# Regrouping a spread-and-gate stage by token thirds, and reordering the long attention steps of a hybrid decoder kernel

## The diff under test

In the stage, one part is now one kind of factor for one third of the tokens and all four tiles (12 parts in the order bonus, root, gate, attention norm), each in four PSUM banks by turns with the other four. VectorE works third by third, the bonus into a buffer of its own, and the bonus's parts wait only for the row factors and not for the square root. In attention ScalarE moves all columns of the turned weights in one instruction, where VectorE moved those from 512 on. From step 16 on VectorE takes the maxima of step + 1 before the merge of step, TensorE makes the scores of step + 2 before the turns of step, ScalarE makes the probabilities of step + 1 before it moves the weights of step, and most pieces of the samples' values move from behind the product to in front of it. Lines of the stage that go are left out here (they stand in the kernel above), as are the renamed events.

```diff
@@ -437,6 +438,10 @@
...
+
+        def third_of(j):
+
+            return slice(j * CH, (j + 1) * CH)
...
@@ -1038,10 +1043,10 @@
             def probs(step):
                 s, n = step % 2, (step // HP + 1) * P
-                if step >= FIRST:
-                    act.wait_ge(*ev.at("o_done", step - 1))
-                elif step >= 2:
+                if step >= 2:
                     act.wait_ge(*ev.at("w_trans_lo", step - 1))
+                if step >= FIRST + 2:
+                    act.wait_ge(*ev.at("w_trans_hi", step - 1 - FIRST))
                 for m in range(2):
                     act.wait_ge(*ev.at("neg_max", 2 * step + m + 1))
                     b = score_at(step, m)
@@ -1063,18 +1068,20 @@
             probs(0)
             for step in range(STEPS):
                 qi, s = step // HP, step % 2
-                if step + 1 < FIRST:
-                    probs(step + 1)
-                act.wait_ge(*ev.at("w_trans_lo", step + 1))
-                lo = min(4, qi + 1) * P
-                sc.activation(wT[s][:, 0:lo], PS[:, 4, 0:lo], ACT.Copy).then_inc(ev["w_lo_moved"], 1)
-                if FIRST <= step + 1 < STEPS:
+                if step + 1 < FIRST or FIRST <= step < STEPS - 1:
                     probs(step + 1)
                 if step == STEPS - 2:
                     act.wait_ge(*ev.at("cum_back0", 16))
                     act.wait_ge(*ev.at("gate_saved0", 8 * GT))
                     act.wait_ge(*ev.at("gate_saved1", 8 * GT))
                     decays(0)
+                act.wait_ge(*ev.at("w_trans_lo", step + 1))
+                if step >= FIRST:
+                    act.wait_ge(*ev.at("w_trans_hi", step + 1 - FIRST))
+                n = (qi + 1) * P
+                sc.activation(wT[s][:, 0:n], PSf[:, 4 * 512:4 * 512 + n], ACT.Copy).then_inc(ev["w_moved"], 1)
+                if step + 1 == FIRST:
+                    probs(step + 1)
                 act.wait_ge(*ev.at("o_done", step + 1))
                 sc.activation(Q[:, step % HP, qi * P:(qi + 1) * P], PS[:, 6, 0:P], ACT.Copy)
                 if step and step % HP == 0:
@@ -1147,13 +1154,15 @@
             sc.activation(Rf[:, 0, :], Rf[:, 0, :], ACT.Sqrt).then_inc(ev["y_root"], 1)
             act.wait_ge(*ev.at("o_inverse", 2 * HP))
             sc.activation(rmix, rmix, ACT.Sqrt).then_inc(ev["o_root"], 1)
...
+            for j in range(NCH):
+                b = third_of(j)
+                act.wait_ge(*ev.at("y_used", 2 * NCH + j + 1))
+                sc.activation(YA[0][:, :, b], CUM[:, :, b], ACT.Copy).then_inc(ev["ya_high"], 1)
             act.wait_ge(*ev.at("wkv_stored", 16))
...
+            for j in range(NCH):
+                b = third_of(j)
+                act.wait_ge(*ev.at("yb_full", j + 1))
+                sc.activation(YB[0][:, :, b], ybonus[:, :, b], ACT.Copy).then_inc(ev["yb_high"], 1)
             split(0, AT_MERGE)
@@ -1486,6 +1495,8 @@
             for step in range(STEPS):
                 qi, s = step // HP, step % 2
                 n = (qi + 1) * P
+                if FIRST <= step < STEPS - 1:
+                    maxima(step + 1)
                 dve.wait_ge(*ev.at("probs_made", 2 * step + 2))
                 inv = small[:, 28 + 2 * s:30 + 2 * s]
                 in_turn(v.reciprocal(inv, small[:, 18 + 4 * s:20 + 4 * s]))
@@ -1494,12 +1505,9 @@
                 in_turn(v.tensor_scalar(p2, p2, inv[:, 1:2], None, ALU.mult))
                 p1 = pr[:, s, 0, 0:n]
                 in_turn(v.scalar_tensor_tensor(p1, p1, inv[:, 0:1], p2, ALU.mult, ALU.subtract).then_inc(ev["w_ready"], 1))
-                if qi >= 4:
-                    dve.wait_ge(*ev.at("w_trans_hi", step + 1 - 4 * HP))
-                    in_turn(v.tensor_copy(wT[s][:, 512:n], PS[:, 5, 0:n - 512]).then_inc(ev["w_hi_moved"], 1))
                 if step + 2 < FIRST:
                     maxima(step + 2)
-                if FIRST <= step + 1 < STEPS:
+                if step + 1 == FIRST:
                     maxima(step + 1)
                 if step < 3:
                     sample_softmax(step)
@@ -1659,33 +1667,54 @@
...
+            def spread_at(part):
+
...
+                return PS[:, part % 2 * HP:part % 2 * HP + HP, 0:CH]
+
+            def ya_low(j):
+
+                b = third_of(j)
+                dve.wait_ge(*ev.at("ya_high", j + 1))
+                in_turn(v.tensor_tensor(YA[1][:, :, b], CUM[:, :, b], YA[0][:, :, b].bitcast(F32), ALU.subtract)
+                        .then_inc(ev["ya_split"], 1))
+
+            def yb_low(j):
+
+                b = third_of(j)
+                dve.wait_ge(*ev.at("yb_high", j + 1))
+                in_turn(v.tensor_tensor(YB[1][:, :, b], ybonus[:, :, b], YB[0][:, :, b].bitcast(F32), ALU.subtract)
...
+
+            for j in range(NCH):
+                b, bonus = third_of(j), spread_at(j)
+                in_turn(v.tensor_tensor(ybonus[:, :, b], Vf[:, :, b], bonus, ALU.mult).then_inc(ev["y_used"], 1))
+            for j in range(NCH):
+                b, root = third_of(j), spread_at(NCH + j)
+                for h in range(HP - 1):
+                    in_turn(v.scalar_tensor_tensor(CUM[:, h, b], CUM[:, h, b], param("rw_ln_w", h), root[:, h], ALU.mult, ALU.mult))
+                in_turn(v.scalar_tensor_tensor(CUM[:, HP - 1, b], CUM[:, HP - 1, b], param("rw_ln_w", HP - 1), root[:, HP - 1],
+                                               ALU.mult, ALU.mult).then_inc(ev["y_used"], 1))
+                in_turn(v.tensor_tensor(CUM[:, :, b], CUM[:, :, b], ybonus[:, :, b], ALU.add))
+            for j in range(NCH):
+                b, gate = third_of(j), spread_at(2 * NCH + j)
+                for h in range(HP - 1):
+                    in_turn(v.scalar_tensor_tensor(CUM[:, h, b], CUM[:, h, b], param("rw_ln_b", h), gate[:, h], ALU.add, ALU.mult))
+                in_turn(v.scalar_tensor_tensor(CUM[:, HP - 1, b], CUM[:, HP - 1, b], param("rw_ln_b", HP - 1), gate[:, HP - 1],
+                                               ALU.add, ALU.mult).then_inc(ev["y_used"], 1))
+                if j:
+                    ya_low(j - 1)
+            for j in range(NCH):
+                b, scale = third_of(j), spread_at(3 * NCH + j)
+                for h in range(HP - 1):
+                    in_turn(v.scalar_tensor_tensor(ybonus[:, h, b], Q[:, h, b], param("da_subln", h), scale[:, h], ALU.mult, ALU.mult))
+                in_turn(v.scalar_tensor_tensor(ybonus[:, HP - 1, b], Q[:, HP - 1, b], param("da_subln", HP - 1), scale[:, HP - 1],
+                                               ALU.mult, ALU.mult).then_inc(ev["yb_full"], 1))
+                if j == 0:
+                    ya_low(NCH - 1)
+                else:
+                    yb_low(j - 1)
+            yb_low(NCH - 1)
...
@@ -1986,6 +2015,10 @@
...
+            def early(f):
+
+                return f % 4 > 0 and (f == 0 or FILL_STEP[f - 1] < FILL_STEP[f] or f % 4 > 1)
+
...
@@ -1997,15 +2030,15 @@
                 qi, h, s = step // HP, step % HP, step % 2
                 if step + 2 < FIRST:
                     scores(step + 2)
-                if FIRST <= step + 1 < 8 * HP:
+                if step + 1 == FIRST:
                     scores(step + 1)
+                if FIRST <= step < STEPS - 2:
+                    scores(step + 2)
                 if step == 2:
                     sample_sums()
                 pe.wait_ge(*ev.at("w_ready", step + 1))
-                pe.wait_ge(*ev.at("w_lo_moved", step))
+                pe.wait_ge(*ev.at("w_moved", step))
                 for t in range(qi + 1):
-                    if t == 4 and step > 4 * HP:
-                        pe.wait_ge(*ev.at("w_hi_moved", step - 4 * HP))
                     last = nc.tensor.transpose(PS[:, 4 + t // 4, (t % 4) * P:(t % 4 + 1) * P],
                                                pr[:, s, 0, t * P:(t + 1) * P], K("ident"))
                     if t == min(3, qi):
@@ -2013,11 +2046,9 @@
                     elif t == qi:
                         last.then_inc(ev["w_trans_hi"], 1)
                 for k in range(4 * NS):
-                    if FILL_STEP[k] == step < FIRST and k % 4:
+                    if FILL_STEP[k] == step and early(k):
                         weight_values(k)
-                pe.wait_ge(*ev.at("w_lo_moved", step + 1))
-                if qi >= 4:
-                    pe.wait_ge(*ev.at("w_hi_moved", step + 1 - 4 * HP))
+                pe.wait_ge(*ev.at("w_moved", step + 1))
                 if step:
                     pe.wait_ge(*ev.at("o_moved", step))
                     square_sum(step - 1, 6, P)
@@ -2029,8 +2060,10 @@
                     if FILL_STEP[4 * b + 3] == step - 1:
                         turn_sums(b)
                 for f in range(4 * NS):
-                    if FILL_STEP[f] == step and (step >= FIRST or f % 4 == 0):
+                    if FILL_STEP[f] == step and not early(f):
                         weight_values(f)
+                if step + 1 == FIRST:
+                    scores(FIRST + 1)
```

(77 more changed lines are left out.)

## The program it belongs to

```python
# B: differential attention, 4 heads, two softmax maps per head (64 wide), values 128 wide
s = q @ k.T * 64 ** -0.5                      # causal
p = softmax(s)                                # per map
w = p[map 0] - lam * p[map 1]
o = w @ v                                     # samples: the same over 2048 cached keys and values
o = rms_norm(o, da_subln) * (1 - lam_init)

# A: RWKV-7 mix, 8 heads of 64, ending per token with
y = (y - mean(y)) * rsqrt(var(y) + eps)       # per head
y = y * ln_w + ln_b
y = (y + sum(r * k * r_k) * v) * (sigmoid(gd) @ g2)

# then
merged = sigmoid(Ga) * (A @ W_pa) + sigmoid(Gb) * (B @ W_pb)
x = x + merged @ W_out
```

## The kernel as it stood

| what | before |
|---|---|
| median of 3 runs | 2872.41 us (2867.37 to 2874.47) |
| the profiled execution | 2871.94 us, span 2870.1 us |
| granted TensorE clock, mean | 0.965 |
| busy: TensorE, VectorE, ScalarE, GpSimd | 2728.9, 1378.8, 655.6, 268.4 us |
| attention over the prompt, in the trace | about 1345 to 1579 us |
| the spread-and-gate stage, in the trace | 1859.4 us (first spread) to 1917.2 us (first product of the merge) |
| TensorE waits from 1440 to 1580 us, by releaser | value DMA 10.3 us, ScalarE's moved weights 9.3, the merge 8.7, the exponentials 7.1, `sample_out` 4.2 |

### One profiled run, no edit

The page is one execution under the profiler, slowest core; times in us unless marked ns, Lnnn a source line. Parts: engine busy times, 40 slices in busy tenths (PEclk is TensorE's granted clock), DMA queues, the critical chain, the costliest instruction groups (busy, mean ns, idle before and its releaser), DMA issues.

```text
span 2870.1 us, 52015 instructions
## 1 busy us (share of the span) xinstructions
PE 2728.9 (95%) x21467; PEld 2576.9 (90%) x21467; DVE 1378.8 (48%) x1461; ACT 655.6 (23%) x1006; POOL 268.4 (9%) x258
## 2 busy tenths in 40 slices
PE   6999999999999999997776999889999999999998
PEld 6999999999999999997343899759999999999998
DVE  4332233223575588767666687555443322332333
ACT  4111111112311222232333222211221101110223
POOL 1000000000001132113000554200000000000000
PEclk7999999999999999998898999869999999999999
DMA  3111111111233445668755000123211111111112
GB/s 104 44 46 50 44 51 44 52 44 40 99 96 107 145 144 179 204 207 297 253 163 148 29 25 29 44 89 125 74 45 49 46 52 44 44 52 44 44 42 76
DMA packets 270206, 252.12 MB, mean 88 GB/s; under 512 B 20724, under 2 KB 216144, under 8 KB 269920
## 3 DMA queue, kind: packets, MB, share of 16 engines
q1 hardware_dynamic: 252960, 189.42, 22.2%
q0 software_dynamic: 16896, 60.40, 5.7%
q10 hardware_dynamic: 192, 0.07, 0.0%
HBM read 209.93 MB, written 39.90 MB: 87 GB/s over the span
## 4 chain that ended last, share of the span: by engine, by line
PE 88%; DVE 7%; ACT 1%; issue 1%; DMA 1%; SPq 1%; DVEq 0%; POOL 0%; ACTq 0%; POOLq 0%
PE ps L1756 73%; PE ps L2066 1%; PE ps L2081 1%; DVE small L1474 1%; PE ps L1800 1%; PE ps L2086 1%; PE ps L2277 1%; PE ps L1963 1%; DMA value_ring<-in_cache_v 1%; PE ps L1920 1%; PE ps L2113 1%; PE ps L1986 1%; PE ps L2121 1%; PE ps L2009 1%; PE ps L2025 0%
## 5 line engine op out<-in xcount | busy, mean ns | idle before, releaser
L1756 PE MATMUL ps<-h_hi,w_hi 128*128 128x344 f32 x3072 | 992.2, 323 | 10.3 <-DVE w_lo L1196 10.3
L1756 PE MATMUL ps<-h_lo,w_hi 128*128 128x344 f32 x3072 | 981.1, 319 | 0.0
L1756 PE MATMUL ps<-h_hi,w_lo 128*128 128x344 f32 x3072 | 980.7, 319 | 0.0
L1756 PEld LDWEIGHTS ps<-h_hi,w_hi 128*128 128x128 f32 x3072 | 578.2, 188 | 25.9 <-issue 19.8
L1756 PEld LDWEIGHTS ps<-h_lo,w_hi 128*128 128x128 f32 x3072 | 578.4, 188 | 2.1 <-issue 1.9
L1756 PEld LDWEIGHTS ps<-h_hi,w_lo 128*128 128x128 f32 x3072 | 578.3, 188 | 0.0
L1756 PE MATMUL ps<-ff_hi,w_hi 128*128 128x344 f32 x1056 | 337.1, 319 | 0.0
L1756 PE MATMUL ps<-ff_lo,w_hi 128*128 128x344 f32 x1056 | 336.6, 319 | 0.0
L1756 PE MATMUL ps<-ff_hi,w_lo 128*128 128x344 f32 x1056 | 336.2, 318 | 0.0
L833 ACT ACTIVATE w_hi<-w_stage 128x1024 fp32r<-128x1024 f32 x194 | 203.8, 1051 | 480.3 <-PE ps L1756 480.3
L1196 DVE TENSOR_TENSOR w_lo<-w_stage,w_hi 128x1024 fp32r<-128x1024 f32 x194 | 239.2, 1233 | 139.2 <-ACT w_hi L833 103.7
(11 more groups left out here) (405 smaller groups left out, 3282.4 us busy)
## 6 DMA issues: line engine op xcount, KB each, us to landing
w_stage<-in_ffn_up SPq DMA_DIRECT2D x176, 256.0 KB, 3.1
key_ring<-in_cache_k SPq DMA_DIRECT2D x128, 256.0 KB, 3.0
value_ring<-in_cache_v SPq DMA_DIRECT2D x128, 256.0 KB, 3.0
w_stage<-in_w_in SPq DMA_DIRECT2D x84, 256.0 KB, 3.3
w_stage<-in_ffn_down SPq DMA_DIRECT2D x80, 256.0 KB, 2.9
gate_save<-tmp POOLq DMA_DIRECT2D x16, 516.0 KB, 4.5
gate_ring<-gate_save POOLq DMA_DIRECT2D x16, 516.0 KB, 4.4
row_ring<-row_save SPq DMA_DIRECT2D x40, 128.0 KB, 3.0
```

What stands on the lines that cost most here:

```text
L1756: last = mm(dense[s][:, j], w[w0][:, k0 + k, :], r[:, k, j * CH:(j + 1) * CH], start=(k == 0 and n == 0), stop=(k == nk - 1 and n == 2))
```

## Measured

The kernel now needs 0.59% more time.

The changed kernel takes 2888.51 us (median of 7 runs, 2880.77 to 2893.16) where the kernel before took 2869.25 us in the same runs: ratio 1.0059, 95% interval 1.0045 to 1.0073. It is slower by 19.3 us. The profiled execution took 2888.27 us (2871.94 before), span 2886.5 us, mean granted clock 0.965 as before.

What follows compares the result with a forecast made beforehand. Long attention steps were taken as bound by a closed chain, replaced by another through engine order, and the stage by TensorE at 1.2 GHz. Attention +18, stage -5: net +13, shaded to +10, 2882 us, range 2855 to 2902.

Steps and rivals of the forecast that it cites:

- two terms: Whole kernel: long attention steps +18 us and the stage a gain of 5 us, net +13.
- Plain steps: Long attention steps that finish no sample: 9.8 us from turns to turns, staying as before, +2 us for all.
- the old chain: Long attention steps before: merge, turns, moved weights, maxima, second exponential, merge; 9.76 us a step with 1024 keys.
- Five sample steps: Long attention: VectorE waits for the sample's turn before the next maxima, about 2.5 us each, +12 us.
- the lower clock: Long attention: stretches at 1.2 GHz, where scores take 3.7 us instead of 2.0, cost about 6 us more.
- Value pieces ahead of the product: Long attention: three steps put two value pieces ahead of the product, +3 us.
- Transfers give back 5 us: Long attention: DMA waits that now fall into idle time give back 5 us.
- The stage: Stage: same 96 TensorE instructions, about 0.6 us each at 1.2 GHz, still bind but start 2.3 us earlier; gain 5 us.
- The prediction's other way: Attention falls to about 8.5 us a step, stage at 2.4 GHz gains 12 us: 2848 us; faster by over 0.3%, chance 0.30.
- The shading from +13 to +10: Whole kernel: the net sum of +13 us was lowered to +10, giving 2882 us.

## Looking back

### Why the prediction was right in its direction and wrong in its two terms

The forecast was 2882 us (2855 to 2902), about 10 us more than before, slower being the likeliest; measured were 2888.5 us against 2869.3 before, 19.3 us more. The main cause of the slowdown is engine order in the long attention steps, which grew from 146.4 to 173.1 us, 19.3 of the 26.7 in the five steps where VectorE waits for a sample's turn ahead of the next maxima; the stage by thirds gave back 13.2 us. With attention put back and the stage kept the kernel took 2853.6 us.

- **Plain steps, forecast +2 us: right mechanism, the sum in part by luck.** The prediction said that taking the maxima and the merge off the old chain would bring nothing, because ScalarE makes the next probabilities only behind its copies of the product, and TensorE's turns stand behind scores that need those probabilities. A step of 1024 keys, forecast at 9.8 us, took 9.94 (9.58 before), ten plain steps together went from 93.2 to 94.8. Eight of the ten grew, by 0.2 to 1.8 us; one fell from 14.96 to 12.55 us, and one near the end from 9.76 to 6.62, where no scores are left to stand in front of the turns, which the prediction had not counted. That it is this order was shown by moving the probabilities ahead of the copies: the ten steps fell to 74.3 us and the kernel to 2860.6 us. So the gain of looking ahead was there, about 20 us, and the place of the exponentials in ScalarE's program held it back. The Trainium skill, in "Perfetto Trace Analysis", section "Tensor Engine Instruction (MATMUL, LD_WEIGHTS)", says that ScalarE, VectorE and GpSimd take their instructions strictly first in, first out; the trace agrees, with exponentials whose maxima were there by 1575.84 us and that start at 1577.61, behind the copies.
- **Five sample steps, forecast +12 us: right mechanism, too small.** VectorE waits in order for the sample's turn (small matmuls that TensorE makes behind the product), and the next maxima wait behind it: 51.7 us of such waits over the long steps, 0.9 before. The five steps grew by 19.3 us (47.1 to 66.3). That is 3.9 us a step where 2.5 were forecast, a part of it at the lower clock, which the prediction kept in a term of its own: in one of these steps the next scores took 3.79 us instead of about 1.8. Finishing the samples behind the maxima took the five steps to 48.5 us but the kernel to 2895.7 us, where pieces of the samples' values that had not landed held the product (19.4 us of waits for transfers). With the pieces put back behind the product as well the kernel took 2870.3 us and the five steps 47.2, against 2889.6 us with the pieces alone put back: 19.3 us for the samples' wait.
- **The first long step, not in the sum: +6.0 us.** The turns of step 16 stand behind the scores of step 18, which wait for the probabilities of step 17, and these for scores made one step earlier; TensorE waited 4.18 us there. The stretch took 12.0 us instead of 6.1 in every variant with scores two steps ahead; no run took this apart.
- **Value pieces ahead of the product, forecast +3 us: not seen.** Put back behind the product, with nothing else changed, they made no difference (2889.6 us). With the samples finished behind the maxima they cost 25.4 us (2895.7 against 2870.3), 12 of them in waits for transfers.
- **Transfers give back 5 us and the lower clock costs 6: not separated.** TensorE's waits for value transfers fell from 10.3 to 1.8 us over the long steps, but much of that time lies in the longer steps now. The granted clock over these steps fell from 0.94 to 0.84, and TensorE's busy time rose from 103.3 to 115.4 us with as many instructions (671 and 670). How much of these 12.1 us lies on the path no run took apart.
- **The stage, forecast -5 us: the step that failed.** The prediction held that TensorE has the same 96 instructions, 0.6 us each at 1.2 GHz, and so still binds the stage. The count was right and the time was not. One part of the stage is one kind of factor for a third of the tokens, eight instructions for the four tiles. Outside the gate, they now read factors from rows 0, 32, 64 and 96 in turn and overlap: eight take 0.86 us at 2.4 GHz and 1.53 at 1.2. TensorE's busy time in the stage fell from 50.1 of 61 us to 21.6 of 47 us, and VectorE became what binds, 42.8 us of the 47, where the prediction gave it 37 in both forms (38.7 measured before). With the four tiles reading the same rows, and attention put back, eight took 2.58 or 4.6 us, the stage 59.8 us, and the kernel lost 11.5 of the 15.2 us that the stage alone gains. The prediction's other way had the stage gain 12 us, by a TensorE at 2.4 GHz; that size came, but by the overlap, at a granted clock of 0.64. The Trainium skill, in "TensorE: Matmul & The Clock Gate", section "Part 3: Packing small matmuls — row/col tiling", says that matmuls of few contraction rows run at the same time when each lies in a row group of its own; the trace agrees, 0.86 us against 2.58, a factor of 3.0.

The two terms that missed nearly cancel: attention +26.7 for a forecast +18, the stage -13.2 for -5. That their sum, +13.5, lies so close to the +13 of the prediction is luck. The shading from +13 to +10 went the wrong way.

The windows of the stage in the kernel before and in the changed one, each with its length, then busy time and instructions of TensorE, weight loads, VectorE, ScalarE and GpSimd, then granted clock, transfer share and GB/s:

```profile
1856.00:1917.00 61.00, 50.14 (x112) 26.71 (x101) 38.67 (x33) 13.33 (x13) 3.64 (x6) 0.58 0.20 67
```

```profile
1886.00:1933.00 47.00, 21.58 (x97) 9.74 (x96) 42.82 (x52) 12.13 (x11) 3.62 (x6) 0.64 0.26 87
```

TensorE's busy time falls by more than half at nearly the same clock. With the four tiles reading the same rows it was 48.8 us of 59 at a granted clock of 0.60, so it is the overlap and not the clock that shortened the stage.

### What to carry to other kernels

When work is brought forward on one engine, write down for each engine the order of one period and follow the loop that it closes: a look-ahead on TensorE and VectorE brings nothing if the third engine still does its part at the old place, and one short operation with a late input (0.17 us here) holds all that stands behind it (about 19 us in five steps). A wait that is removed can return as the wait for a transfer that it had hidden (1.8 to 19.4 us here), so test such fixes together with what feeds the next step. Lay the small row factors of four tiles on rows 0, 32, 64 and 96 and issue the four tiles one after another: eight instructions took 1.53 us at 1.2 GHz. Three column blocks of the same tile one after another did not overlap: twelve instructions took 7.21 us.

### What the runs showed of the hardware that was not expected

- Matmuls of 1 or 2 contraction rows and 344 columns in four different groups of 32 rows overlap: eight instructions in 0.86 us (2.4 GHz) or 1.53 us (1.2 GHz), against 2.58 and 4.6 us in one group, a third of the time.
- The granted clock of the stage hardly moved with TensorE's busy time: 0.64 with TensorE busy 21.6 of 47 us, 0.58 with 50.1 of 61 us.
